# Both openings of a two-layer diffusion trunk reordered, and the prompts' FFT on mirrored halves

## The chip, the cores and the metric

One Trainium2 chip; the program runs on 8 of its cores, each working on its own data with no exchange between them. The even cores (0, 2, 4, 6) each compute one latent sequence of 1024 tokens ("latents", group S); the odd cores each compute eight prompts of 256 tokens ("prompts", in two groups P and Q of four). The metric is the device time in microseconds (us) of the slowest core, from the host's view; lower is better. All times of one core are counted from its first instruction.

## The reference

Two layers, on context tokens (prompts) and latent tokens with the same weights. Each layer is x + gate * mixer(RMSNorm(x) * (1 + scale) + shift), and shift, scale and gate come from SiLU(cond) @ w_mod + b_mod. Layer 0's mixer is a Hyena branch (what the change touches) and a differential attention; layer 1's is a grouped-query attention.

```
def hyena_filters(length, w1, b1, freq, w2, b2, w3):
    ...                                     # z: position features of each tap
    hid = jnp.sin(fr * (z @ w1 + b1))
    hid = jnp.sin(fr * (hid @ w2 + b2))
    filt = (hid @ w3).reshape(length, HY_ORDER, 2, HY_CH)
    return filt * window[:, None, None, :]

def bidir_long_conv(z, k_fwd, k_bwd, skip):
    kc = jnp.concatenate([k_fwd, jnp.zeros_like(k_fwd[:1]), k_bwd[:0:-1]], axis=0)
    spec = jnp.fft.rfft(z, n=2 * length, axis=1) * jnp.fft.rfft(kc, axis=0)[None]
    y = jnp.fft.irfft(spec, n=2 * length, axis=1)[:, :length]
    return y + z * skip

def even_mixer(...):
    hy_u, hy_g, q, k, v, df_g = jnp.split(h @ w_in, EV_SPLITS, axis=-1)
    z, g1, g2 = jnp.split(short_conv(hy_u, conv_w, conv_b), 3, axis=-1)
    for o, g in enumerate((g1, g2)):
        z = g * bidir_long_conv(z, filt[:, o, 0], filt[:, o, 1], skip[o])
    y_a = z * jax.nn.silu(hy_g)
```

## The kernel before

Every core runs one hand-written instruction list per engine: PE (TensorE), DVE (VectorE), ACT (ScalarE), POOL (GpSimd, which issues the weight loads) and SP (SyncE, which issues the x tiles and tables). Engines meet through counting semaphores. The order on each engine is written out by hand. No scheduler moves anything: what an engine waits for holds up all that stands behind it.

**Latents, opening.** A small network of two sine layers makes the filter's hidden features. Each layer is worked in two halves of 512 taps: PE matmul (L866), four DVE operations that make the argument (L2346 to L2355), ACT sine (L1906). The matrix w3 is needed as sums and differences (`w3sd`), which POOL makes (four operations, L1503). Then a table `FRONT`, the same for PE, DVE and ACT, sets the rest. "T" k (8 of them, L817) applies w3 to 128 taps for both orders, and DVE multiplies by the window (L2322) that ACT made (L1829). "X" k takes two 128-token tiles of x: ACT squares and sums them (L1738), takes Ln and Exp for the inverse root (L1847, L1850) and scales the tile (L1746); PE transposes it (L756) and ACT copies the result out (L1763, `first_raw`). "M" f is a quarter of the modulation vectors (L737), from a 1 MB piece of w_mod that POOL loads (L1445) into one of two buffers. "K" (4 of them, L837) is a quarter of the filter's spectrum by a 32-matmul transform each, "H" applies scale and shift to the transposed x. Behind the table stands the input projection with the short convolution (`conv`, L959), 16 channel chunks of 128 channels.

**Prompts, opening.** The same parts for a filter of 256 taps: sine layers, taps (`taps_of`), spectrum (`filter_spectrum`, L915, with three one-row matmuls L919 for the skip term, whose three parts POOL makes in `skip_rows`), modulations, tile scaling on DVE (L2195), and the first two conv chunks (`conv_first`, L799) ahead of `conv`.

**Prompts, layer 0.** `conv` runs 16 chunks for a group of 1024 tokens. Chunks 0 to 11 give z, g1 and g2 (ACT L1931 and L1937, DVE L2403 and L2410, a transpose on PE L944 copied out by DVE L2418); chunks 12 to 15 are the gates (ACT Silu L1942, DVE L2424). Then `fft_p` runs the table `FFT_P`: "F" is a forward transform for one order and half of the sequences (PE L1059, 32 matmuls; ACT cast L1987; DVE products L2491 twice and sum L2494), "I" an inverse (L1074 for the first order, L1080 for the second, DVE L2507), and "R" a ride: a late modulation (L737) and a quarter of the q projection (L1092), which does not depend on the transforms.

## Time and profile before

| what | us |
|---|---|
| median of 3 runs (lowest to highest) | 752.73 (751.12 to 754.52) |
| profiled execution, device time | 752.15 |
| its span, slowest core (core 7, prompts) | 749.9 |
| latents: cores 0, 2, 4, 6 | 747.6, 745.6, 749.2, 748.9 |
| prompts: cores 1, 3, 5, 7 | 745.4, 738.9, 743.2, 749.9 |
| core 7, from its first to its last instruction: PE busy | 681.6 (91%) |

The time of an execution is the slowest core's span and 2.25 us around it. The two kinds of core end within 0.7 us of each other (749.9 and 749.2), on different programs. A row of the timeline is: start, duration, engine, line, operation, output and inputs, shape, count, and in brackets the idle time ahead of it with what ended it. The granted clock is 1.00 where TensorE ran at the higher of its two levels for as long as the row says.

### The profile page before, as it was taken

To read this page: it belongs to the slowest core of one execution; us is meant where nothing else is said; L and a number is where in the kernel's file an instruction comes from. 1 tells how busy PE (TensorE), PEld (TensorE's weight loads), DVE (VectorE), ACT (ScalarE), POOL (GpSimd) and SP (SyncE) were. 2 spreads that over 40 slices of the span, in tenths; PEclk is the share of its full clock that TensorE was granted. 3 is DMA by queue.
4 is the path that set the end of the run, shared out by engine and by line. 5 is a ranking of instruction groups with operands and counts; after the bars stand their busy time and mean duration, and the time that the engine had idled before them with its cause. 6 is when DMAs were issued, how large, how long until landed. Compare 5 with 4: busy or idle time off the path is not lost.

```text
span 749.9 us, 14376 instructions; the slowest of 8 cores (738.9 to 749.9 us)
## 1 busy us (share of the span) xinstructions
PE 681.6 (91%) x4852; PEld 392.2 (52%) x4852; DVE 457.1 (61%) x818; ACT 440.2 (59%) x912; POOL 118.8 (16%) x111
## 2 busy tenths in 40 slices
PE   1599999999899989999999999998989999898895
PEld 0244544466476645444576766446445644563552
DVE  2746865887358866749844588536506653570586
ACT  3634597423379756654534796788355549844562
POOL 2400100101304400100112054010034400000000
PEclk9999999999999999999999999999999999999999
DMA  7996994553720244636638202365720005475023
GB/s 257 167 172 154 213 202 69 99 111 77 140 107 3 38 76 85 115 55 113 93 90 171 99 3 52 66 139 129 155 48 10 2 6 89 99 192 184 1 85 144
DMA packets 32330, 77.03 MB, mean 103 GB/s; under 512 B 3481, under 2 KB 15386, under 8 KB 31868
## 3 DMA queue, kind: packets, MB, share of 16 engines
q0 software_dynamic: 14512, 44.83, 35.9%
q1 hardware_dynamic: 17136, 30.68, 11.5%
q8 instruction: 43, 0.70, 0.4%
q10 hardware_dynamic: 604, 0.53, 0.2%
q14 instruction: 35, 0.29, 0.1%
HBM read 99.88 MB, written 20.97 MB: 161 GB/s over the span
## 4 chain that ended last, share of the span: by engine, by line
PE 67%; ACT 11%; DVE 11%; issue 5%; DMA 4%; SPq 1%; DVEq 0%; ACTq 0%; POOLq 0%
PE pball L1092 13%; PE pball L959 13%; PE pball L1338 13%; PE pball L1183 5%; PE pball L1228 4%; PE pball L1294 3%; ACT sb_region L2005 3%; PE pball L1215 3%; ACT sb_region L2008 3%; DVE sb_region L2491 3%; PE pball L1059 2%; PE pball L756 2%; PE pball L1074 2%; ACT sb_region L2042 2%; DMA sb_x<-x_first 2%
## 5 line engine op out<-in xcount | busy, mean ns | idle before, releaser
L2100 ACT ACTIVATE sb_region<-pball 128x1024 bf16<-128x1024 f32 x64 | 64.2, 1018 | 29.7 <-PE pball L1215 29.4
L1092 PE MATMUL pball<-sb_hT,sb_wbuf 128*128 128x512 bf16 x288 | 66.4, 379 | 2.2 <-DVE sb_gate_bc L2838 1.4
L1092 PE MATMUL pball<-sb_region,sb_wbuf 128*128 128x512 bf16 x288 | 66.1, 379 | 0.0
L1883 ACT ACTIVATE sb_ring<-sb_x 128x1024 bf16<-128x1024 f32 (+1 forms) x32 | 33.2, 1039 | 27.2 <-DVE sb_x L2860 22.1
L1338 PE MATMUL pball<-sb_wide,sb_ybuf 128*128 128x256 bf16 (+1 forms) x256 | 46.8, 326 | 1.2 <-DVE sb_ybuf L2816 0.9
L1931 ACT COPY sb_region<-pball 128x512 f32<-128x512 f32 x48 | 26.9, 580 | 33.4 <-PE pball L959 22.8
L2491 DVE TENSOR_TENSOR sb_region<-sb_region,sb_spec 128x2048 bf16<-128x2048 bf16 x32 | 37.8, 1222 | 12.9 <-ACT sb_region L1987 10.9
L1092 PEld LDWEIGHTS pball<-sb_hT,sb_wbuf 128*128 128x128 bf16 x288 | 27.3, 98 | 34.1 <-issue 3.9
L2403 DVE SCALAR_TENSOR_TENSOR sb_region<-sb_region,sb_vA 128x1024 f32<-128x1024 f32 x24 | 30.8, 1284 | 21.2 <-ACT sb_region L1937 21.2
L1092 PEld LDWEIGHTS pball<-sb_region,sb_wbuf 128*128 128x128 bf16 x288 | 27.5, 98 | 31.0
L2027 ACT ACTIVATE sb_region<-pball 128x512 bf16<-128x512 f32 x40 | 23.1, 599 | 33.0 <-PE pball L1092 32.9
L1987 ACT CAST sb_region<-pball 128x1024 bf16<-128x1024 f32 x32 | 30.5, 1023 | 12.9 <-PE pball L1059 9.1
L1294 PE MATMUL pball<-sb_region 128*128 128x130 bf16 x512 | 35.3, 221 | 1.3 <-DVE sb_ring L2786 0.7
L2860 DVE TENSOR_TENSOR sb_x<-pball,sb_x 128x512 f32<-128x512 f32 x52 | 35.5, 682 | 0.6 <-PE pball L1338 0.6
L1294 PEld LDWEIGHTS pball<-sb_region 128*128 128x128 bf16 x512 | 31.2, 98 | 3.0 <-issue 2.7
L2410 DVE SCALAR_TENSOR_TENSOR sb_region<-sb_region,sb_vA 128x1024 bf16<-128x1024 f32 x24 | 30.8, 1284 | 2.5
L1338 PEld LDWEIGHTS pball<-sb_wide,sb_ybuf 128*128 128x128 bf16 x256 | 23.8, 98 | 15.3 <-issue 2.6
L2076 ACT COPY sb_ring<-pball 128x256 f32<-128x256 f32 x32 | 11.7, 373 | 33.0 <-DVE sb_ybuf L2507 12.7
L1937 ACT ACTIVATE sb_region<-sb_region,sb_vB,sb_vA 128x1024 f32<-128x1024 f32 x24 | 29.8, 1241 | 2.2
L1338 PE MATMUL pball<-sb_third,sb_ybuf 128*128 128x512 bf16 x128 | 30.3, 380 | 0.0
L959 PE MATMUL pball<-sb_region,sb_wbuf 128*128 128x512 bf16 x128 | 30.3, 395 | 0.0
L1338 PE MATMUL pball<-sb_spec,sb_ybuf 128*128 128x512 bf16 x128 | 30.2, 379 | 0.0
(233 smaller groups left out, 1452.5 us busy)
## 6 DMA issues: line engine op xcount, KB each, us to landing
sb_wbuf<-ev_w_in POOLq DMA_DIRECT2D x20, 512.0 KB, 9.5
y_p<-sb_x SPq DMA_DIRECT2D x16, 512.0 KB, 4.0
sb_wbuf<-od_w_in POOLq DMA_DIRECT2D x14, 512.0 KB, 5.7
sb_ring<-ev_w_in POOLq DMA_DIRECT2D x12, 512.0 KB, 7.5
sb_x<-x_first SPq DMA_DIRECT2D x8, 512.0 KB, 11.8
sb_x<-w_mod_first POOLq DMA_DIRECT2D x4, 1024.0 KB, 19.4
sb_x<-x_second SPq DMA_DIRECT2D x8, 512.0 KB, 5.3
sb_modw<-w_mod_late POOLq DMA_DIRECT2D x8, 512.0 KB, 5.1
```

The costliest lines, as they stand in the source:

```text
L959: mm = te.matmul(pb[b], wb[:, kc, c2 * 128:(c2 + 1) * 128], xT[:, kc, tb * 512:(tb + 1) * 512], start=(kc == 0), stop=(kc == 7))
L1092: mm = te.matmul(pb[b], wb[:, kc, c2 * 128:(c2 + 1) * 128], HT(*a.tag)[:, kc, tb * 512:(tb + 1) * 512], start=(kc == 0), stop=(kc == 7))
L1183: mm = te.matmul(pb[b][:, 0:256], HT(g, l)[:, kc, n * 128:(n + 1) * 128], wb[:, kc, :], start=(kc == 0), stop=(kc == 7))
L1294: mm = te.matmul(pb[b][:, c:c + 130], E[e % 8][:, col:col + 128], a.Va[:, kt, kv, :], start=(u, b) not in opened, stop=last, skip_group_ch ...
L1338: mm = te.matmul(pb[b][:, c0 % 512:c0 % 512 + n], ybuf[:, kc, t * 128:(t + 1) * 128], w[:, kc, :], start=(kc == 0), stop=(kc == 7))
L1883: ac.activation(junk[:, c0:1024], x_of[g][:, t, c0:1024], AF.Square, accum_out=ss[:, t:t + 1]).then_inc(*done("ada_act", (g, l + 1, "sq", t)))
L1987: ac.copy(Xp[n % 2][:, c], pball[:, b * 512:(b + 2) * 512].rearrange("p (s c) -> p s c", s=2)).then_inc(*done("fft_act", (g, "x", o, sp, j ...
L2100: ac.activation(E[i % 8], pball[:, b * 512:(b + 2) * 512], AF.Exp, scale=a.scale).then_inc(*done("att_act", (a.tag, "E", i)))
L2403: ve.scalar_tensor_tensor(U, rw[:, :, 0:hy.seglen], vA[:, 88 + cc:89 + cc], U, ALU.mult, ALU.add).then_inc(*done("conv_dve", (g, "U1", cc)))
L2410: ve.scalar_tensor_tensor(dst, rw[:, :, 2:2 + hy.seglen], vA[:, 112 + cc:113 + cc], U, ALU.mult, ALU.add).then_inc(*done("conv_dve", (g, " ...
L2491: ve.tensor_tensor(prod[:, q], X, by, ALU.mult).then_inc(*done("fft_dve", (g, "prod", o, sp, j)))
L2860: ve.tensor_tensor(x_of[g][:, t, c], pb[b], x_of[g][:, t, c], ALU.add).then_inc(*done("wout_dve", (g, l, "x", t, i)))
```

## The change

**Latents, opening.** (1) The four w3 sums and differences go from POOL to DVE, behind `sine_argument` of the halves that end the chain. (2) A sine of one column (`first_sine`) stands ahead, so that its table is loaded early. (3) The squares of x tiles 0 and 1 (`front_square`) stand on ACT ahead of the last two sines, and wait for those tiles. (4) One table becomes three, `FRONT_PE`, `FRONT_DVE` and `FRONT_ACT`; the x tiles are scaled on DVE and no longer on ACT; Ln and Exp are done for a pair of tiles. M0 and M1 stand behind X6, M2 and M3 behind K1. (5) The four w_mod pieces get a buffer each; POOL holds their loads until x tiles 3, 5 and 7 have landed. (6) The exponentials of the attention's lambda go to the end.

**Prompts, opening.** `first_sine`; the skip rows on DVE, at partitions 0, 32 and 64 of one 65-row operand, so that one matmul replaces three; taps ahead of the scaling of tiles 0 to 3; the second order's spectrum, the last two modulations and `conv_first` (now in four parts of two chunks of the contraction) interleaved.

**Prompts, FFT.** The short convolution writes the first half of a sequence's tokens reversed, so two DVE operations of half the width replace one in chunks 0 to 7. DVE makes sum and difference of the mirrored halves (`folded`: two 128x2048 operations at chunk 9 for the first order, two 128x1024 operations behind each first-order inverse for the second). A forward transform then needs one matmul where it took two, for all of both orders. The first order's forward transforms, with their casts, products and sums, go into the gate chunks 12 to 15 (`FIRST_F`). Q's squares go from P's conv to the rides of P's FFT, and its inverse roots to that stage's end. Two tables (FhalfP, FmirrorP) are loaded on SP behind the spectrum's last matmul.

```diff
-                first_w = [x_buf[1][:, 2 * (f if role == "prompts" else 2 + f % 2):...] for f in range(4)]
+            if role == "latents":
+                first_w = [x_buf[1][:, c:c + 2, :]... for c in (4, 6)] + [RV(off, [16, 256], BF16) for off in (32768, OFF_ZP)]
...
-                FRONT = ([("M", 0)] + [("T", kt) for kt in range(4)] + [("X", 0)] + [("T", 4), ("T", 5)] + [("X", 2)] +
-                         [("M", 1), ("T", 6), ("T", 7), ("X", 4), ("K", 0), ("X", 6), ("M", 2), ("K", 1), ("M", 3), ("H", 0),
-                          ("K", 2), ("K", 3)])
+                FRONT_PE = [("T", 0), ("T", 1), ("T", 2), ("X", 0), ("T", 3), ("T", 4), ("X", 2), ("T", 5), ("T", 6), ("X", 4),
+                            ("T", 7), ("K", 0), ("X", 6), ("M", 0), ("M", 1), ("K", 1), ("M", 2), ("M", 3), ("K", 2), ("K", 3)]
...
-            FFT_P = [("R", 0, 0), ("F", 0, 0), ("R", 1, 0), ("F", 0, 1), ("R", 2, 0), ("R", 3, 0), ("I", 0, 0), ("R", 4, 0),
-                     ("I", 0, 1), ("F", 1, 0), ("R", 5, 0), ("F", 1, 1), ("R", 6, 0), ("I", 1, 0), ("R", 7, 0), ("I", 1, 1)]
+            FIRST_F = {12: (0, 0), 13: (0, 1), 14: (1, 0), 15: (1, 1)}
+            FFT_P = [("I", 0, 0), ("R", 0, 0), ("I", 0, 1), ("R", 1, 0), ("F", 1, 0), ("R", 2, 0), ("F", 1, 1), ("R", 3, 0),
+                     ("R", 4, 0), ("I", 1, 0), ("R", 5, 0), ("I", 1, 1), ("R", 6, 0), ("R", 7, 0)]
...
-                                    for s_ in range(2):
-                                        for kk in range(2):
-                                            mm = te.matmul(pb[b + s_], FfP[:, kk, r * 128:(r + 1) * 128],
-                                                           HY[g].zT[:, kk, 2 * sp + s_, :], start=(kk == 0), stop=(kk == 1))
+                        for s_ in range(2):
+                            mm = te.matmul(pb[b + s_], FhalfP[:, r * 128:(r + 1) * 128],
+                                           z_part(g, o, c)[:, 2 * sp + s_, :], start=True, stop=True)
...
-                            for i in range(3):
-                                mm = te.matmul(pb[b], ones_b[0:1, :], skip3[:, i, o * 512:(o + 1) * 512],
+                            mm = te.matmul(pb[b], ones_b[0:65, :], skip_parts[:, o * 512:(o + 1) * 512], start=False, stop=True)
...
-                    if role == "latents" and f >= 2:
-                        pool.wait_ge("mod_pe", (0, 2 * (f - 2)))
+                    if role == "latents":
+                        pool.wait_ge(f"ld_x{(3, 5, 7, 7)[f]}", "first")
...
+                    first_sine()
+                    sine("S", 0, 0)
+                    sine("S", 0, 1)
+                    setup()
+                    front_square(0, junk)
+                    sine("S", 1, 0)
+                    front_square(1, junk)
+                    sine("S", 1, 1)
...
+                        if what == "X":
+                            for t in (k, k + 1):
+                                dve.wait_ge("ada_act", (g, 0, "rs", k))
+                                ve.tensor_scalar(xn_of(g, 0, t), x_of[g][:, t, :], rs_of[g, 0][:, t:t + 1], None,
+                                                 ALU.mult).then_inc(*done("ada_dve", (g, 0, "xn", t)))
...
+                            for o, d in {(0, 1): ((0, 0), (0, 1)), (1, 0): ((1, 0),), (1, 1): ((1, 1),)}.get((lay, tb), ()):
+                                ve.tensor_tensor(w3sd[:, o, d, :], w3f[:, o, 0, :], w3f[:, o, 1, :],
+                                                 ALU.subtract if d else ALU.add).then_inc(*done("filt_dve", ("w3", o)))
...
+                        if g != "S" and cc == 9:
+                            ve.tensor_tensor(z_sum, hy.zT[:, 1], hy.zT[:, 0], ALU.add)
+                            ve.tensor_tensor(hy.zT[:, 0], hy.zT[:, 1], hy.zT[:, 0], ALU.subtract)
...
+                            for c, op in ((1, ALU.add), (0, ALU.subtract)):
+                                ve.tensor_tensor(HY[g].zT[:, c, two, :], z_halves[:, 1], z_halves[:, 0], op)
```

How the instructions stand in a row, first on PE in the latents' opening, behind the second sine layer's matmuls. L737 is a modulation, L817 a T, L756 the transposes of a pair of tiles, L837 half of a K. Before:

```order
L866 MATMUL pball<-sb_hT,sb_third 64x512 x2
L737 MATMUL pball<-sb_sc,sb_x 128x2 x32
L817 MATMUL pball<-sb_wide,sb_third 128x512
...
L817 MATMUL pball<-sb_wide,sb_third 128x512 x13
L756 MATMUL pball<-sb_ident_b,sb_region 128x128 x16
L817 MATMUL pball<-sb_wide,sb_third 128x512 x8
L756 MATMUL pball<-sb_ident_b,sb_region 128x128 x16
L737 MATMUL pball<-sb_sc,sb_x 128x2 x32
L817 MATMUL pball<-sb_wide,sb_third 128x512 x8
L756 MATMUL pball<-sb_ident_b,sb_region 128x128 x16
L837 MATMUL pball<-sb_region,sb_ring 128x512 x16
```

After, where the lines are L758 (modulation), L841 (T), L777 (transposes) and L861 (K):

```order
L890 MATMUL pball<-sb_hT,sb_third 64x512 x2
L841 MATMUL pball<-sb_wide,sb_third 128x512
...
L841 MATMUL pball<-sb_wide,sb_third 128x512 x9
L777 MATMUL pball<-sb_ident_b,sb_region 128x128 x16
L841 MATMUL pball<-sb_wide,sb_third 128x512 x8
...
L841 MATMUL pball<-sb_wide,sb_third 128x512 x4
L861 MATMUL pball<-sb_region,sb_ring 128x512 x16
L861 MATMUL pball<-sb_ybuf,sb_ring 128x512 x16
L777 MATMUL pball<-sb_ident_b,sb_region 128x128 x16
L758 MATMUL pball<-sb_sc,sb_x 128x2 x64
```

M0 and M1 have left the stretch ahead of K0 and stand behind X6; the T's and X's are spread more evenly. On ACT of the same cores, from the sines on (L1906 sine, L1738 square, L1746 scaling; ld_x0 is the landing of x tile 0). Before:

```order
L1906 ACTIVATE sb_hT<-sb_region 64x512 [waits filt_dve] x2
L1711 ACTIVATE sb_sc<-sb_vA 128x8 [waits set_dve]
L1712 ACTIVATE sb_sc<-sb_vA 128x8
L1906 ACTIVATE sb_third<-sb_region 64x512 [waits filt_dve] x2
L1716 ACTIVATE sb_lamt<-sb_lamt 1x2 [waits set_dve]
L1829 ACTIVATE sb_spec<-sb_gate_bc,sb_vB 128x512 [waits ada_dve,ld_dl]
L1829 ACTIVATE sb_spec<-sb_gate_bc,sb_vB 128x512 x3
L1738 ACTIVATE sb_gate_bc,sb_ss_S<-sb_x 128x1024 [waits ld_x0]
L1847 ACTIVATE sb_rs_S<-sb_ss_S,sb_epsc 128x1 [waits ada_act]
L1850 ACTIVATE sb_rs_S<-sb_rs_S 128x1 [waits ada_act]
L1746 ACTIVATE sb_region<-sb_x,sb_rs_S 128x1024 [waits ada_act]
```

After (L1918 `first_sine`, L1924 sine, L1749 square, L1862 and L1865 Ln and Exp of a pair):

```order
L1918 ACTIVATE sb_first_exp<-sb_epsc 128x1 [waits set_dve]
L1924 ACTIVATE sb_hT<-sb_region 64x512 [waits filt_dve] x2
L1722 ACTIVATE sb_sc<-sb_vA 128x8 [waits set_dve]
L1723 ACTIVATE sb_sc<-sb_vA 128x8
L1749 ACTIVATE sb_gate_bc,sb_ss_S<-sb_x 128x1024 [waits ld_x0,ada_dve]
L1924 ACTIVATE sb_third<-sb_region 64x512 [waits filt_dve]
L1749 ACTIVATE sb_gate_bc,sb_ss_S<-sb_x 128x1024 [waits ld_x1,ada_act]
L1924 ACTIVATE sb_third<-sb_region 64x512 [waits filt_dve]
L1845 ACTIVATE sb_spec<-sb_gate_bc,sb_vB 128x512 [waits ld_dl]
L1845 ACTIVATE sb_spec<-sb_gate_bc,sb_vB 128x512 x3
L1862 ACTIVATE sb_rs_S<-sb_ss_S,sb_epsc 128x2 [waits ada_act]
L1865 ACTIVATE sb_rs_S<-sb_rs_S 128x2 [waits ada_act]
```

The last two sines now stand behind squares that wait for x tiles; the scaling has left ACT. Last, PE of the prompts from the last conv chunks into the FFT of a group. Before (L959 conv, L1059 forward):

```order
L959 MATMUL pball<-sb_hT,sb_wbuf 128x512 x32
L959 MATMUL pball<-sb_hT,sb_ring 128x512 x64
L737 MATMUL pball<-sb_sc,sb_modw 128x2 x16
L1092 MATMUL pball<-sb_hT,sb_wbuf 128x512 x8
L1059 MATMUL pball<-sb_region,sb_wide 128x512 x16
```

After (L1000 conv, L963 forward, L1103 first-order inverse):

```order
L1000 MATMUL pball<-sb_hT,sb_ring 128x512 x16
L963 MATMUL pball<-sb_ybuf,sb_wide 128x512 x2
L963 MATMUL pball<-sb_region,sb_wide 128x512 x2
L1000 MATMUL pball<-sb_hT,sb_ring 128x512 x16
L963 MATMUL pball<-sb_ybuf,sb_wide 128x512 x2
L963 MATMUL pball<-sb_region,sb_wide 128x512 x2
L1103 MATMUL pball<-sb_region,sb_wide 128x512 x16
L758 MATMUL pball<-sb_sc,sb_modw 128x2 x16
L1120 MATMUL pball<-sb_hT,sb_wbuf 128x512 x8
```

Four forward matmuls stand behind each gate chunk, and the stage behind conv begins with an inverse.

## Rows read from the trace of the kernel before

**Rows 1.** Span and mean granted clock of the three cores that end last.

```profile
core 4: 749.2 us, clock 0.958
...
core 6: 748.9 us, clock 0.956
core 7: 749.9 us, clock 0.989
```

**Rows 2.** Timeline of core 4 (latents), sine chain: start, duration, engine, line, operation.

```profile
19.57 1.28 ACT L1906 ACT_TABLE_LOAD   x1 [19.57 <-DVE sb_region L2355]
...
23.17 5.62 DVE L2352 TENSOR_SCALAR sb_region<-sb_region 64x512 f32<-64x512 f32 x1
23.58 4.92 POOL L1503 TENSOR_TENSOR sb_wide<-sb_region 64x512 bf16<-64x512 f32 x4
...
32.23 0.42 DVE L2352 TENSOR_SCALAR sb_region<-sb_region 64x512 f32<-64x512 f32 x1
```

**Rows 3.** Timeline of PE, core 6, at the modulation ahead of the first T.

```profile
36.76 0.99 PE L737 MATMUL pball<-sb_sc,sb_x 128*128 128x2 bf16 x32 [4.92 <-DMA sb_x<-w_mod_first]
```

**Rows 4.** Timeline of PE, core 4, from the first T to conv.

```profile
39.35 0.61 PE L817 MATMUL pball<-sb_wide,sb_third 64*128 64x512 bf16 x1
...
45.70 4.87 PE L817 MATMUL pball<-sb_wide,sb_third 64*128 64x512 bf16 x11
...
72.35 4.74 PE L837 MATMUL pball<-sb_region,sb_ring 128*128 128x512 bf16 x15 [0.22 <-issue]
...
85.08 0.85 PE L756 MATMUL pball<-sb_ident_b,sb_region 128*128 128x128 bf16 x8 [4.54 <-ACT sb_region L1746]
...
114.84 2.54 PE L959 MATMUL pball<-sb_hT,sb_wbuf 128*128 128x512 bf16 x11
```

**Rows 5.** Windows, core 4: length, then PE, PEld, DVE, ACT, POOL busy.

```profile
39.00:72.00 33.00, 26.05 (x134) 11.29 (x133) 19.12 (x20) 27.19 (x45) 3.63 (x6) 1.00 0.65 139
```

**Rows 6.** Lines, ACT of core 4, 39:90: busy, mean ns, idle.

```profile
L1746 ACT ACTIVATE sb_region<-sb_x,sb_rs_S 128x1024 bf16<-128x1024 f32 x8 | 9.2, 1148 | 0.7
```

**Rows 7.** DMA issues, KB, us to landing: core 4 at 16.6.

```profile
sb_x<-x_first SPq DMA_DIRECT2D x1, 512.0 KB, 10.3
```

**Rows 8.** The same: core 4 at 22.8, core 7 at 8.3 and 24.5.

```profile
sb_x<-x_first SPq DMA_DIRECT2D x1, 512.0 KB, 34.8
...
sb_x<-x_first SPq DMA_DIRECT2D x2, 512.0 KB, 12.9
...
sb_x<-w_mod_first POOLq DMA_DIRECT2D x2, 1024.0 KB, 24.6
```

**Rows 9.** Lines of DVE, core 7, 20 to 65 us.

```profile
L2195 DVE TENSOR_SCALAR sb_region<-sb_x,sb_rs_P 128x1024 bf16<-128x1024 f32 x8 | 7.1, 950 | 3.7 <-ACT sb_rs_P L1790 3.7
```

**Rows 10.** Timeline of PE, core 7 (prompts), from the spectrum to conv.

```profile
44.36 1.46 PE L919 MATMUL pball<-sb_ybuf,sb_ones_b 1*128 1x512 bf16 x3
...
52.99 5.67 PE L799 MATMUL pball<-sb_hT,sb_wbuf 128*128 128x512 bf16 x16
58.49 1.74 PE L737 MATMUL pball<-sb_sc,sb_x 128*128 128x2 bf16 x64
...
65.05 3.62 PE L959 MATMUL pball<-sb_hT,sb_wbuf 128*128 128x512 bf16 x16
```

**Rows 11.** Timeline of PE, core 3 (prompts), at the start of conv.

```profile
56.60 1.67 PE L959 MATMUL pball<-sb_hT,sb_wbuf 128*128 128x512 bf16 x7
```

**Rows 12.** Lines of core 7, 109 to 165 us (P's FFT).

```profile
L2491 DVE TENSOR_TENSOR sb_region<-sb_region,sb_spec 128x2048 bf16<-128x2048 bf16 x16 | 18.9, 1222 | 6.4 <-ACT sb_region L1987 5.4 <-DVE sb_region L2494 1.0
...
L1059 PE MATMUL pball<-sb_region,sb_wide 128*128 128x512 bf16 x64 | 14.5, 379 | 0.0
...
L1080 PE MATMUL pball<-sb_wide,sb_region 128*128 128x256 bf16 x64 | 7.3, 272 | 1.8 <-DVE sb_region L2494 1.8
...
L2424 DVE TENSOR_TENSOR sb_region<-sb_region 128x512 bf16<-128x512 bf16 x8 | 3.4, 426 | 6.2 <-ACT sb_region L1942 6.1
```

**Rows 13.** The page of core 7, costliest groups: the short convolution on DVE.

```profile
L2403 DVE SCALAR_TENSOR_TENSOR sb_region<-sb_region,sb_vA 128x1024 f32<-128x1024 f32 x24 | 30.8, 1284 | 21.2 <-ACT sb_region L1937 21.2
```

339 lines of the change are left out of this document (188 added, 151 removed).

## The prediction

> **What bounds the kernel now.** I read the spans of the cores first. The time is the slowest core's, and two different programs end together: core 7 (prompts) at 749.9 us, cores 4 and 6 (latents) at 749.2 and 748.9 [rows 1]. So the change gains only as much as the lesser of what it gains on the two. The profiled execution took 752.15 us, which is core 7's span and 2.25 us around it, and lies 0.6 us under the median of 752.73; sums below are made against spans, and 2.25 is added at the end. On the prompts PE is busy for 91% of the span (table), so what counts there is PE work taken away and PE idle time closed. On the latents the opening is a chain of hand-overs, read from the timeline: the sine chain up to the first T at 39.35 us, the T stage up to the first K at 72.35, the K stage up to conv at 114.84 on core 4 [rows 4]. From there to the end core 4 needs 749.2 - 114.84 = 634.4 us, and nothing of the change touches that stretch. On the prompts a lead won before conv lasts: core 3 starts conv at 56.60 [rows 11], 8.45 us ahead of core 7's 65.05 [rows 10], and its span (738.9 in the table) is 11 shorter. I take 1 for 1 on both kinds.
>
> **Latents, sine chain.** A table load of 1.28 us stands between the first argument and its sine; loaded early, it is gone: -1.28. The third argument operation took 5.62 us where its twin took 0.42, and it ran while POOL worked 4.92 us on w3 [rows 2]; with those four off POOL, DVE is not held: -5.2. The w3 work now costs DVE time between the halves; the nearest row is the 128x1024 operation of two inputs at 1.28 [rows 13], so about 0.65 for one of 512, and two of the four stand ahead of the last sine: +1.3, between 0 (hidden in sine waits) and 2.6. M0 stood ahead of the first T and took 0.99 [rows 3]: -1.0. That makes 39.35 - 6.2 = 33.2 on core 4.
>
> The Trainium skill has a rule on this row (SBUF — State Buffer, section Who interferes with whom): DVE and GpSimd share a port pair as an exclusive lock, and the later one is blocked for the whole instruction. The trace agrees (5.62 beside 4.92). By the rule all of the 5.2 goes; if it were only that DVE waited for something else, the sum would be 5 us worse.
>
> A new wait enters: the last two sines stand on ACT behind the squares of tiles 0 and 1, and T waits for the last sine. Tile 0 was issued at 16.66 and landed 10.3 later [rows 7], at 26.95 on core 4; tile 1 follows 1.5 us later when nothing else loads (tiles of core 7 [rows 8] came at such a pace), and the w_mod loads now wait until tile 3 is in. So square 1 ends near 28.5 + 1.2 = 29.7, ahead of the last argument at about 31: no cost on core 4. Cores 0 and 6 load some 2 us later; core 6 had its first T behind M0, at 37.8, after a wait of 4.92 us for the w_mod piece [rows 3], which leaves the path. I take 35 there: a gain of 2.8 on core 6 against 6.2 on core 4.
>
> **Latents, T stage (33.0 us, 39.35 to 72.35).** PE was busy for 26.05 of 33.00 [rows 5]; of this M1 is 1.0, which moves behind X6. The 7 us of idle time lie ahead of the transposes, which wait for ACT's scaling (as the 4.54 in [rows 4] does). ACT was busy 27.19 of 33 and gives up 8 scalings of 1.15 = 9.2 us [rows 6], and half of the Ln and Exp. They go to DVE, which was busy 19.12 [rows 5] and gets 6 scalings ahead of K0 at 0.68 to 0.95 (8 in 7.1 us on core 7, [rows 9]): 19.12 + 5.7 = 24.8. So PE bounds, at 25.0, with DVE right behind it; hand-overs between two engines that are so close leave some idle time. I take 28 for the stage: -5, between -8 (PE floor) and -2 (DVE's queue holds the transposes up).
>
> **Latents, K stage (42.5 us).** X6 waited 4.54 us for ACT's scaling [rows 4] and as it goes on 2.1 more; with the tiles scaled long before, these 6.6 go. M0 and M1 come in: +2.0. H now waits for M3 and stands behind K2 on DVE, with K3 behind it; 31 and more matmuls of K3 cover its DVE time. Small waits near M2 and M3 (0.4, 0.7, 0.9 before) stay or grow by 1. Net -4, between -6 and -1. The first 15 matmuls of K0 took 4.74 us, where 16 at full pace take 3.62 [rows 4, 10]: TensorE is slow for the first microseconds and this I keep.
>
> Sum: core 4 15.2, so conv at 99.6 and the end at 734.0. Core 6: 2.8 + 5 + 4 = 11.8, and 0.6 for a K stage that was longer by some 1.5: 748.9 - 12.4 = 736.5. All four w_mod pieces (12.3 us each when two follow one another, [rows 8]) have time: the first issues near 32, the last lands near 70, and M3 is wanted near 82.
>
> **Prompts, opening.** Three one-row matmuls take 1.46 us on PE [rows 10]; they become one, for each of four parts: 4 x 0.97 = -3.9 at that pace. 16 conv matmuls took 5.67 where 16 take 3.62 at full pace [rows 10]. But modulations 2 and 3 (58.49) need pieces of w_mod; the two, issued at 24.5, took 24.6 us (median, [rows 8]), and the last was there at about 52. POOL's loads are one queue of 1 MB pieces, so they don't come much sooner. Behind the last piece stand 32 modulation matmuls (0.9), their DVE work and a last conv_first part (about 3.5): conv can start at about 56.5. So core 7 gains 8 (to 65.05 - 8 = 57), between 2 and 9; the cores that were ahead gain less, and don't end last. The skip rows and windows on DVE lie in waits for matmuls.
>
> **Prompts, FFT, twice (P and Q).** Removed: 32 of 64 forward matmuls, 128x512 at 3.62 / 16 = 0.226 issue to issue (with the tail; 0.2165 without): -6.9 a group. The 1.8 us wait for the last sum ahead of L1080 [rows 12] goes too, since a ride more stands there. Added: in each gate chunk DVE has two gate products of 0.43, two of 1.22 and a sum of 1.22 [rows 12], 4.5 us, and PE has 16 + 4 matmuls, 4.3: DVE ends about 1 us late over four chunks, and the first inverses wait for it, 1 to 3 us. Halves of the short convolution and the fold of z lie where DVE had 21.2 us idle in this line [rows 13]. The two folds behind each inverse (128x1024, half of a 1.22) delay the second order's forward by 1.2 us, which a ride covers. Net per group -6.9 - 1.8 + 1..4 = -4.7 to -7.7: -9.4 to -15 for both, and I take -12.
>
> Core 7: 749.9 - 8 - 12 = 729.9. So the latents bind, core 6 at 736.5; with 2.25 us, 738.7, and I say **738.5 us**.
>
> **The rivals.** (a) The prompts bind. The opening gains only 2, since the w_mod queue sets it, and DVE, late in the gate chunks, leaves 9.4 of the FFT: 749.9 - 11.4 + 2.25 = 740.8; with no gain in the opening 742.8. For: the loads keep PE busy with nothing; against: PE was slow, not idle, in 52.99 to 58.66. (b) The latents gain half. The x tiles land as before, the last at 22.8 + 34.8 = 57.6 [rows 8]; ACT's sines then wait for tiles, and w_mod pieces 2 and 3, issued behind tile 7, land at 57.6 + 24.6 = 82, about when they are wanted. The sine chain gains 0 to 3, the stages 5 to 6: 748.9 - 7 + 2.25 = 744. For: three 512 KB tables share the DMA engines with the tiles; against: the w_mod loads that competed now wait. The Trainium skill names a trap here (SBUF — State Buffer, section SBUF: two separate sides): loads issued on the GpSimd queue starve while DVE runs an operation that takes both ports, and scalings may be such. By that page it adds up to 8 x 0.95 = 7.6 us to the pieces, which is then a wait of as much at M2: 751; no row here shows such a starving. (c) Little changes: one core of either kind gains nothing (a sine chain held by its tiles, with a DVE-bound T stage): 749 to 756. (d) Slower: TensorE stays slow through the K stage. With its work cut up differently the 128 matmuls of K0 to K3 and 32 of conv could run at about 0.43 us as the T stage did (11 in 4.87 [rows 4]) and not at 0.22: 160 x 0.21 = 34 us against a gain of 15, so 749.2 + 19 + 2.25 = 770; it decides against the change from 75 slow matmuls on. Against: in the trace before the first 15 matmuls of K0 took 4.74 us in all [rows 4], so the slow pace ended within them. (e) More: T stage at PE's floor and the sine chain at 31 on every core: 733 or less.
>
> **Numbers.** The forecast (734 to 741): 0.48. (a) 740 to 743: 0.13. (b) 741 to 748: 0.15. (e) under 734: 0.10. (c) 0.08. (d) 0.06. The range of 8 in 10 takes in the forecast, (a), (b) and the upper half of (e): 731 to 748. A measurement of this kernel tells about 0.5% from no change, 3.8 us: faster 0.86, within it 0.08, slower 0.06.
>
> **What would show it.** On the latents: no DVE operation of over 1 us in the sine chain; first T at 33 on core 4 and 35 on core 6; K0 at 61 to 63; no wait over 1 us ahead of X6; conv at 100 to 102.5. On the prompts: conv of core 7 near 57; 32 forward matmuls a group; conv and FFT of P together, 65.05 to 164.1 before (99 us), now 92 to 94. The latents' spans should be the largest. It is wrong if the first T waits on ACT for x tiles, if M2 or M3 wait for a load, if the granted clock or the pace of K0 to K3 falls, or if the stretch behind conv, 634 us on core 4, gets longer.

## The result and the profile after

| | before | changed |
|---|---|---|
| median (lowest to highest), us | 752.61 (751.12 to 754.52) | 741.67 (740.77 to 742.95) |
| ratio, 95% interval | | 0.9859 (0.9835 to 0.9884) |
| profiled execution | 752.15 | 742.95 |
| spans of the latents, cores 0, 2, 4, 6 | 747.6, 745.6, 749.2, 748.9 | 739.4, 736.9, 741.8, 734.7 |
| spans of the prompts, cores 1, 3, 5, 7 | 745.4, 738.9, 743.2, 749.9 | 736.6, 732.0, 738.7, 741.5 |

In a few executions (one of the changed kernel, 781.07 us) the cores of one die had a much lower granted clock, 0.89 to 0.91 in that one, and took far longer; they are left out of all numbers here. The kernel is 10.6 us faster (1.41%). The forecast was 738.5 us, in a range of 731 to 748: the time is in the range, but just outside the likeliest case's own band (734 to 741), where rivals (a) and (b) had theirs. 14 us of gain were forecast and 10 to 11 came.

Where the time went, by stage, from the PE timelines of the profiled executions. Each number is the mean over the four cores of a kind, in us.

| latents | before | changed | | prompts | before | changed |
|---|---|---|---|---|---|---|
| first argument to first T | 22.2 | 16.0 | | start of conv | 61.5 | 55.5 |
| first T at | 39.2 | 32.6 | | conv of P | 52.3 | 57.8 |
| T stage (first T to K0) | 32.8 | 28.2 | | FFT stage of P | 47.1 | 39.5 |
| K stage (K0 to conv) | 43.1 | 43.2 | | projection of P | 33.3 | 34.8 |
| conv at | 115.1 | 104.0 | | conv and FFT of Q | 109.2 | 105.8 |

So the latents gained 11.1 us ahead of conv, all of it in the sine chain and the T stage. The prompts gained 6.0 ahead of conv, 2.2 in P's conv and FFT and 3.4 in Q's. Not all of it reached the end. The latents' mean span fell by 9.6 us (747.8 to 738.2): on the mean the stretch behind conv grew by 1.5, on core 4 by 3.1 (634.4 to 637.5). The prompts' fell by 7.2 of 11.7: 1.6 went in P's projection, which on core 7 ran at a granted clock of 0.95 where it had 1.00, 0.9 in Q's, and the rest elsewhere.

The chain of operations that had the 5.62 us row [rows 2], in the timeline of DVE and ACT on core 4 of the changed kernel (start, duration, engine, line, operation; in brackets the idle time ahead):

```profile
22.50 0.68 DVE L2389 SCALAR_TENSOR_TENSOR sb_region<-sb_region 64x512 f32<-64x512 f32 x1
23.11 1.28 DVE L2400 TENSOR_TENSOR sb_wide<-sb_region 64x512 bf16<-64x512 f32 x2
...
25.93 0.42 DVE L2386 TENSOR_SCALAR sb_region<-sb_region 64x512 f32<-64x512 f32 x1
```

```profile
25.60 1.06 ACT L1749 ACTIVATE sb_gate_bc<-sb_x 128x1024 bf16<-128x1024 f32 x1 [0.61 <-DMA sb_x<-x_first]
...
27.23 0.63 ACT L1924 ACTIVATE sb_third<-sb_region 64x512 bf16<-64x512 f32 x1 [0.48 <-DVE sb_region L2389]
```

No operation is stretched, the table load is gone from the chain, and square 0 waits 0.61 us for its tile and costs the sine behind it nothing (that sine waits for DVE). The same core's PE from the last T to conv, which answers to [rows 4]:

```profile
57.51 1.88 PE L841 MATMUL pball<-sb_wide,sb_third 64*128 64x512 bf16 x4
60.09 6.04 PE L861 MATMUL pball<-sb_region,sb_ring 128*128 128x512 bf16 x16 [0.69 <-DVE sb_region L2358]
65.96 3.62 PE L861 MATMUL pball<-sb_ybuf,sb_ring 128*128 128x512 bf16 x16
69.94 1.05 PE L777 MATMUL pball<-sb_ident_b,sb_region 128*128 128x128 bf16 x16 [0.37 <-DVE sb_x L2367]
70.83 0.94 PE L758 MATMUL pball<-sb_sc,sb_x 128*128 128x2 bf16 x32
73.40 0.94 PE L758 MATMUL pball<-sb_sc,sb_x 128*128 128x2 bf16 x32 [1.62 <-DVE sb_x L2367]
74.20 5.30 PE L861 MATMUL pball<-sb_region,sb_ring 128*128 128x512 bf16 x16
79.33 3.62 PE L861 MATMUL pball<-sb_ybuf,sb_ring 128*128 128x512 bf16 x16
83.37 1.74 PE L758 MATMUL pball<-sb_sc,sb_region 128*128 128x2 bf16 x64 [0.42 <-DVE sb_x L2367]
86.71 6.37 PE L861 MATMUL pball<-sb_region,sb_ring 128*128 128x512 bf16 x16 [1.61 <-DVE sb_x L2367]
92.92 3.62 PE L861 MATMUL pball<-sb_ybuf,sb_ring 128*128 128x512 bf16 x16
```

X6's wait of 4.54 us is down to 0.37. But the first half of K0, K1 and K2 takes 6.04, 5.30 and 6.37 us where 16 matmuls at full pace take 3.62. A matmul of 512 columns takes 0.216 us at TensorE's upper level (2.4 GHz) and 0.427 at the lower (1.2 GHz), so here 33 of the 128 matmuls of K0 to K3 ran slowly. Over the four cores there are 9 to 19 such matmuls before (mean 14) and 21 to 35 after (mean 29). Ahead of each slow start of K1 and K2 stands a wait, and modulation matmuls only two columns wide. Windows of the same core (start and end, length, busy time of PE, PEld, DVE, ACT and POOL, granted clock, DMA share, GB/s) show the lower level there:

```profile
40.00:50.00 10.00, 8.17 (x35) 3.71 (x34) 9.77 (x12) 9.25 (x18) 2.71 (x5) 1.00 1.04 170
...
70.00:80.00 10.00, 8.38 (x100) 4.82 (x101) 2.91 (x6) 2.92 (x4) 0.00 (x0) 0.83 0.32 81
80.00:90.00 10.00, 7.97 (x86) 4.00 (x85) 5.21 (x8) 1.67 (x2) 0.00 (x0) 0.78 0.23 54
```

The 1.00 of the T stage (first row) isn't to be trusted. The trace of this core has no record of its clock before a rise at 65.0 us, inside K0, and the T matmuls (0.42 us from one to the next) and the first 12 of K0 run at the pace of the lower level; there the level is read from the pace. The same holds for the 1.00 in [rows 5].

Nor is 29 a fixed property of this order. Six other kernels below have the same order of the K stage, and their mean count of slow matmuls is 17.5 to 31.5 and the stage 40.7 to 43.3 us long (mean of all seven 42.3). The lowest of them, f_split_only, runs the same program on the latents' cores as the changed kernel. K1 and K2 began slowly in 46 of the 56 cases, and at full pace in ten behind the same waits, as here on core 4 of f_split_only:

```profile
86.69 3.61 PE L861 MATMUL pball<-sb_region,sb_ring 128*128 128x512 bf16 x16 [1.61 <-DVE sb_x L2365]
```

Why those ten did is open.

PE of a prompts core (core 1) where the first order's forward now stands and behind it:

```profile
107.43 0.59 PE L963 MATMUL pball<-sb_ybuf,sb_wide 128*128 128x512 bf16 x2
107.86 0.59 PE L963 MATMUL pball<-sb_region,sb_wide 128*128 128x512 bf16 x2
108.30 3.62 PE L1000 MATMUL pball<-sb_hT,sb_ring 128*128 128x512 bf16 x16
...
113.71 3.61 PE L1103 MATMUL pball<-sb_region,sb_wide 128*128 128x512 bf16 x16 [0.93 <-ACT sb_region L1936]
...
125.08 1.93 PE L963 MATMUL pball<-sb_region,sb_wide 128*128 128x512 bf16 x8
128.02 0.54 PE L758 MATMUL pball<-sb_sc,sb_modw 128*128 128x2 bf16 x16 [1.01 <-ACT sb_region L1936]
...
130.14 2.00 PE L963 MATMUL pball<-sb_region,sb_wide 128*128 128x512 bf16 x8
133.51 0.54 PE L758 MATMUL pball<-sb_sc,sb_ring 128*128 128x2 bf16 x16 [1.36 <-ACT sb_region L1936]
...
144.69 3.65 PE L1108 MATMUL pball<-sb_wide,sb_region 128*128 128x256 bf16 x32 [1.09 <-ACT sb_ybuf L1990]
```

A gate chunk is 4.3 us and has no wait in it on this core, so DVE keeps up; the first inverse behind them waits 0.93 us, for an ACT cast. In the FFT stage a forward is 8 matmuls in 1.9 us, and the ride behind it waits 1.01 and 1.36 us: all four pairs of banks are taken, and ACT's casts (L1936, 1.03 each, four a forward) free them one by one (the bracket names this cast; that it frees a bank is read from the code). The 1.8 us wait of [rows 12] is gone, as forecast, and four shorter ones (4.4 us in all) are there.

### The profile page after: what moved, and what is told of

Read it like the earlier page. It is cut to its first block, busy times and chain, and to the rows that moved or that the text cites. A ratio compares the mean times of both kernels' runs of the same rounds, so it can differ in the third digit from the quotient of the medians.

```text
span 741.5 us, 14281 instructions; the slowest of 8 cores (732.0 to 741.8 us)
## 1 busy us (share of the span) xinstructions
PE 665.1 (90%) x4780; PEld 384.2 (52%) x4780; DVE 469.9 (63%) x851; ACT 442.2 (60%) x913; POOL 112.3 (15%) x107
## 3 DMA queue, kind: packets, MB, share of 16 engines
q1 hardware_dynamic: 17424, 30.94, 11.7%
## 4 chain that ended last, share of the span: by engine, by line
PE 65%; ACT 12%; DVE 9%; DMA 8%; issue 5%; ACTq 1%; DVEq 0%; POOL 0%; POOLq 0%
PE pball L1120 13%; PE pball L1000 13%; PE pball L1366 12%; PE pball L1211 6%; PE pball L1256 4%; DMA sb_ring<-ev_w_in 3%; PE pball L1322 3%; ACT sb_region L2023 3%; PE pball L1243 2%; DMA sb_wbuf<-ev_w_in 2%; ACT sb_region L2026 2%; PE pball L1103 2%; PE pball L963 2%; ACT sb_region L2060 1%; PE pball L1269 1%
## 5 line engine op out<-in xcount | busy, mean ns | idle before, releaser
L1896 ACT ACTIVATE sb_ring<-sb_x 128x1024 bf16<-128x1024 f32 (+1 forms) x32 | 33.3, 1041 | 27.3 <-DVE sb_x L2919 22.1
L1953 ACT COPY sb_region<-pball 128x512 f32<-128x512 f32 x48 | 27.5, 583 | 31.0 <-PE pball L1000 28.2
L1120 PEld LDWEIGHTS pball<-sb_hT,sb_wbuf 128*128 128x128 bf16 x288 | 27.6, 98 | 33.3 <-issue 2.7
L1936 ACT CAST sb_region<-pball 128x1024 bf16<-128x1024 f32 x32 | 30.7, 1026 | 4.4 <-DVE sb_region L2435 2.9
L2826 DVE RECIPROCAL sb_small<-pball 128x6 f32<-128x6 f32 x32 | 6.1, 192 | 42.4 <-PE pball L1322 42.4
L1000 PE MATMUL pball<-sb_region,sb_wbuf 128*128 128x512 bf16 x128 | 30.7, 398 | 0.0
L1366 PE MATMUL pball<-sb_third,sb_ybuf 128*128 128x512 bf16 x128 | 30.3, 380 | 0.0
L1366 PE MATMUL pball<-sb_spec,sb_ybuf 128*128 128x512 bf16 x128 | 30.3, 379 | 0.0
L1000 PE MATMUL pball<-sb_hT,sb_ring 128*128 128x512 bf16 x128 | 29.6, 386 | 0.0
## 6 DMA issues: line engine op xcount, KB each, us to landing
sb_x<-x_first SPq DMA_DIRECT2D x8, 512.0 KB, 11.7
```

Of the source, the lines that this page charges most:

```text
L1000: mm = te.matmul(pb[b], wb[:, kc, c2 * 128:(c2 + 1) * 128], xT[:, kc, tb * 512:(tb + 1) * 512], start=(kc == 0), stop=(kc == 7))
L1120: mm = te.matmul(pb[b], wb[:, kc, c2 * 128:(c2 + 1) * 128], HT(*a.tag)[:, kc, tb * 512:(tb + 1) * 512], start=(kc == 0), stop=(kc == 7))
L1366: mm = te.matmul(pb[b][:, c0 % 512:c0 % 512 + n], ybuf[:, kc, t * 128:(t + 1) * 128], w[:, kc, :], start=(kc == 0), stop=(kc == 7))
L1896: ac.activation(junk[:, c0:1024], x_of[g][:, t, c0:1024], AF.Square, accum_out=ss[:, t:t + 1]).then_inc(*done("ada_act", (g, l + 1, "sq", t)))
L1936: ac.copy(Xp[j][:, c], pball[:, b * 512:(b + 2) * 512].rearrange("p (s c) -> p s c", s=2)).then_inc(*done("fft_act", (g, "x", o, sp, j, c)))
```

## The experiments

Theory at this point: (A) the latents' K stage gained nothing because TensorE ran slowly in it, after waits that the new order made; (B) the prompts' forward transforms gained less than their matmuls because ACT's casts stand bare; (C) the two programs end together, so neither alone shows. The latents' and the prompts' cores run different programs on different data, so most kernels carry one edit to each, and each is read from its own cores. "Mean span" is over the four cores of a kind and all of a kernel's executions; for the kernel before it is 748.4 to 749.3 (latents) and 744.7 to 745.8 (prompts), for the changed one 737.4 and 736.9. Stage lengths are from one profiled execution of each kernel, means over its four cores.

**One program at a time.** The changed latents' code with the prompts' code of before, and the reverse.

> The latents' program of the changed kernel beside the prompts' program of the kernel before. Theory (two programs that end together, and nothing passes between them): latents' spans as in the changed kernel, 735 to 742, first T at 32 to 34, conv at 102 to 107; prompts' spans as before, 739 to 750, so the time stays near 751 and the verdict is the same. Rival (the cores share more than the chip's supply, and the prompts' loads or clock gain from the latents' quieter opening): prompts' spans fall by over 3 us on the average and the time is 747 or less.

Measured: 746.9 us, ratio 0.9926 (0.9907 to 0.9946). Latents' mean span 737.3, as in the changed kernel; prompts' 743.4, where 19 executions of the kernel before beside this run gave 745.8. The rival's 3 us aren't there, but 2.4 are, and that is more than the scatter explains (the four executions of this kernel have means of 742.3 to 744.4, the 19 of the kernel before 743.8 to 748.7). The time was 4 us below the 751 expected for two reasons. The latents no longer set the maximum over eight cores: in the kernel before their slowest core is at 751.3 (mean), the prompts' at 748.7. And the prompts' own slowest core came down to 745.2.

> The latents' program of the kernel before beside the changed prompts' program. Theory: latents as before, 745 to 749 with conv at 114 to 117; prompts 732 to 741.5; time about 750. Rival (the prompts' conv at 55 to 57, 5 to 10 us earlier, is owed to the latents, which load less in their opening): prompts' conv moves back by over 2 us.

Measured: 750.98 us, ratio 0.9985 (0.9965 to 1.0006): the prompts' whole gain, mean span 734.4 (11 us less), doesn't show in the time, since the latents stay at 746.8. That again is 2.5 us less than in the 19 executions of the kernel before (749.3), with the latents' program as it was. conv starts at 57.3 (mean) against 55.5 beside the changed latents, 1.8 us later, just short of the rival's 2; in latents_only the prompts' old program, beside the changed latents, had conv at 59.8 where the kernel before has 61.5. Single cores differ by more than that (54.9 to 59.3), so neither theory nor rival is settled. (C) holds in that neither part alone brings the time down by what it gains. But the two programs aren't independent: with the other kind of core changed, each unchanged program was 2.4 to 2.5 us shorter. No trace here shows by what.

**Scaling back on ACT; the first order's forward back in the FFT stage.**

```
-  DVE: ve.tensor_scalar(xn_of(g, 0, t), x_of[g][:, t, :], rs...)      (latents)
+  ACT: ac.activation(xn_of(g, 0, t), x_of[g][:, t, :], AF.Identity, scale=rs...)
-  FIRST_F = {12: (0, 0), 13: (0, 1), 14: (1, 0), 15: (1, 1)}          (prompts)
+  FIRST_F = {}      and the order FFT_P of the kernel before
```

> The changed kernel with one part undone in each program. Latents: the x tiles are scaled on ACT again, in pairs. Theory (ACT's scaling held the transposes, and DVE has room): 8 x 1.15 us come back to ACT, first T to K0 goes from 28 to 31 or 32 us and conv moves from about 104 to 107 or 108; rival (DVE is what bounds the T stage now, since it was busy for 9.7 of 10 us there): it gets shorter, 26 us or less, and conv is at 102. Prompts: the halved forward transforms stay, but the first order's stand in the FFT stage again and not in the gate chunks. Theory (in the gate chunks DVE and ACT have room for them, and what is left waits for casts): conv takes 53 us and the FFT stage 43 to 45, in sum 96 to 98 against 96 in the changed kernel; rival (DVE's 4.5 us for a gate chunk of 4.3 us of matmuls paces them): the sum is 94 or less.

Measured: ratio 0.9954 (0.9936 to 0.9972). Latents: T stage 30.3 us against 28.2, K stage 43.3, conv at 108.0. So the move of 9.2 us of ACT work to DVE is worth 2.1 us, not the whole 4.6 that the T stage gained; about 1 us of the rest is M1, which left the stage, and no run splits what remains. 1.7 of the 4.0 us at conv are a later first T (34.3). Prompts: conv 53.2 and FFT 48.2, 101.4 in sum, against 99.5 before. I had expected 96 to 98. **Halving the matmuls alone makes this stretch longer.** PE's busy time in the FFT stage fell by 5.7 us on core 1 and its length grew by 0.6; the waits of that core's PE over conv and FFT:

```profile
PE pball L758 <- ACT sb_region L1940: 3.5, 3, 1.4
PE pball L1108 <- DVE sb_region L2438: 3.2, 2, 2.0
PE pball L963 <- DVE sb_ring L2562: 0.8, 2, 0.5
PE pball L1103 <- ACT sb_ybuf L1994: 0.7, 1, 0.7
```

(columns: who waits, for whom, us in total, times, longest). Half is ACT's casts, half DVE's products and folds. The kernel before had one wait of 1.8 us there.

**The fourth corner: full forward transforms, in the gate chunks; M0 and M1 in the T stage.**

```
-  ("X", 2), ("T", 5), ("T", 6), ("X", 4), ("T", 7), ("K", 0), ("X", 6), ("M", 0), ("M", 1), ("K", 1)
+  ("X", 2), ("T", 5), ("M", 0), ("T", 6), ("X", 4), ("T", 7), ("M", 1), ("K", 0), ("X", 6), ("K", 1)
-  mm = te.matmul(pb[b + s_], FhalfP[:, r * 128:(r + 1) * 128], z_part(g, o, c)[:, 2 * sp + s_, :], ...)
+  for kk in range(2): mm = te.matmul(pb[b + s_], FfP[:, kk, ...], HY[g].zT[:, kk, 2 * sp + s_, :], ...)
   (and no folds, one operation per short convolution, the old inverse table)
```

> Latents: M0 and M1 move from behind X6 into the T stage (behind T5 and T7). Theory (in the K stage M1 waits 1.6 us for a bank that DVE frees, and the pause lets TensorE fall to its low pace): K0 to conv falls from 43.2 to 39 or 40 us with 15 slow matmuls in K0 to K3 where the changed kernel had 21 to 35, while the T stage takes 1 us more, 29 us; rival (slow pace follows any short wait and K1 or K2 has others): 43 again. Prompts: the forward transforms use both halves again (two matmuls where the change has one, no folds), but stand where the change puts them. It is the other corner of a square: before 99.3 us for P's conv and FFT stage; halved alone 100.9; both 96.1. Theory (moving the first order's part pays, halving pays nothing since casts and products pace the stage): 96 to 97.5; rival (matmuls count as soon as they stand in the gate chunks): 99 or more.

Measured: ratio 0.9908 (0.9877 to 0.9939). Prompts: conv 60.0 and FFT 38.8, 98.8 in sum. With this the square of P's conv and FFT stage (us, means over four cores) is complete:

| | forward in the FFT stage | first order's forward in the gate chunks |
|---|---|---|
| two matmuls | 99.5 (before) | 98.8 |
| one matmul (halves) | 101.4 | 97.3 (changed; 96.0 in prompts_only) |

Neither edit pays alone (-0.7, +1.9); together they pay 2.2 to 3.4. Q's conv and FFT say the same: 109.2 before, 110.4 with halves alone, 109.2 with the move alone, 105.8 with both. I had expected the move alone to pay 2 to 3, and it paid 0.7: the rival's 99 was nearly right. Here PE's waits on core 1 come to 0.8 us, so matmuls count, and with halves the casts do. The gain needs fewer matmuls where there is other matmul work that covers the casts.

Latents: T stage 29.6, K stage 38.6, conv at 100.7. The 4.6 us in the K stage are 1.7 of modulations moved out, 1.0 less idle time (M1's wait of 1.62 is gone, others grew), and fewer slow matmuls (20 for 29, 1.9). K2 still started slowly behind M3 on all four cores; 20 slow matmuls are also what this order's neighbours show by themselves (17.5 to 31.5), so only the first two terms are owed to the edit for sure.

**Filling the K stage's waits with matmuls.** Six behind M0 and eight behind M3, into a bank that is free; their output is not used.

```
                             first_mods(k, b)
+                            for _ in range({0: 6, 3: 8}.get(k, 0)):
+                                te.matmul(pb[b + 1], ident_b[:], fab[0][:, 0, 0, :], start=True, stop=True)
```

The forward in four pieces (G, one pair of halves each), used here and in three other runs:

```
+            FFT_P = [("I", 0, 0), ("R", 0, 0), ("I", 0, 1), ("R", 1, 0), ("G", 0, 0), ("R", 2, 0), ("G", 0, 1), ("R", 3, 0),
+                     ("G", 1, 0), ("R", 4, 0), ("G", 1, 1), ("R", 5, 0), ("I", 1, 0), ("R", 6, 0), ("I", 1, 1), ("R", 7, 0)]
```

> Latents: behind M0 six and behind M3 eight matmuls of 512 columns into an unused bank; their output counts for nothing. They fill the waits ahead of M1 and of K2. Theory (pauses of 1.6 us in which PE does only narrow matmuls bring the slow start of K1 and K2): slow matmuls in K0 to K3 fall from 29 (mean) to 18 or fewer, K0 to conv 41 us or less although 14 matmuls are added; rival: the slow matmuls stay (25 or more) and the stage grows by 1 to 3 us to 44 to 46. Prompts: split forward as before, spans 730 to 733.

Measured: 736.07 us, ratio 0.9787 (0.9752 to 0.9822). PE of core 4:

```profile
72.40 1.46 PE L873 MATMUL pball<-sb_region,sb_ident_b 128*128 128x512 bf16 x6
74.16 0.94 PE L758 MATMUL pball<-sb_sc,sb_x 128*128 128x2 bf16 x32 [0.30 <-DVE sb_x L2367]
74.96 3.61 PE L861 MATMUL pball<-sb_region,sb_ring 128*128 128x512 bf16 x16
78.41 3.62 PE L861 MATMUL pball<-sb_ybuf,sb_ring 128*128 128x512 bf16 x16
82.44 1.74 PE L758 MATMUL pball<-sb_sc,sb_region 128*128 128x2 bf16 x64 [0.42 <-DVE sb_x L2367]
84.04 1.89 PE L873 MATMUL pball<-sb_region,sb_ident_b 128*128 128x512 bf16 x8
85.79 3.61 PE L861 MATMUL pball<-sb_region,sb_ring 128*128 128x512 bf16 x16
```

K1 and K2 start at full pace (3.61 for 5.30 and 6.37). On all four cores both do, eight starts of eight, where 46 of 56 were slow without the filling, and the trace of core 4 has no fall of the granted clock between 66.2 and 172 us. So (A) is shown in kind: it was the pace, and filling the waits keeps it. Its size is less sure. Slow matmuls fell from 29 to 10 and the K stage from 43.2 to 39.1 us, with 14 matmuls more in it, against the changed kernel's profile; against f_split_only, which differs from this kernel by the 14 matmuls alone, it is 17.5 to 10 and 40.7 to 39.1 us. The filling is worth 1.6 to 4.1 us of this stage. The latents' mean span says 2.6 (735.6 to 733.0), and the intervals of the two ratios overlap (0.9787 and 0.9839).

**w3 back on POOL; forward in four pieces.**

```
-  DVE: ve.tensor_tensor(w3sd[:, o, d, :], w3f[:, o, 0, :], w3f[:, o, 1, :], ...)   in the sine chain
+  POOL: the same four, ahead of its w_mod loads
```

> Latents: the w3 sums and differences are made on POOL again, now ahead of its loads. Theory (a POOL operation that reads SBUF holds DVE's): one DVE argument operation takes 3 to 6 us again and the first T is 3 to 5 us later, at 36 to 38; rival (the stall was a matter of its place only, and the work hides behind the second layer's waits): the first T moves by under 1 us. Prompts: the second order's forward is cut into four pieces with a ride between each two. Theory (with half the matmuls the four casts of 1.03 us for each forward stand bare, and the rides behind wait for a bank, 1.0 and 1.4 us): both waits go, the FFT stage of 39 us is 36.5 to 37.5, for both groups; rival (DVE's products pace it, so the wait only moves to the inverses): the stage stays at 38.5 or more.

Measured: ratio 0.9827 (0.9799 to 0.9854). Latents: first argument to first T 16.9 us, first T at 34.0. With w3 on DVE, the eight kernels with the w_mod loads held gave 15.0 to 17.2 us (16.0 in the changed kernel, 17.2 in latents_only), mean 16.0. DVE and POOL of core 4:

```profile
21.94 0.80 DVE L2387 TENSOR_SCALAR sb_region<-sb_region 64x512 f32<-64x512 f32 x1
22.85 1.29 DVE L2390 TENSOR_SCALAR sb_region<-sb_region 64x512 f32<-64x512 f32 x1
24.24 1.56 DVE L2393 SCALAR_TENSOR_TENSOR sb_region<-sb_region 64x512 f32<-64x512 f32 x1
```

```profile
21.20 5.73 POOL L1515 TENSOR_TENSOR sb_wide<-sb_region 64x512 bf16<-64x512 f32 x4 [20.50 <-DMA sb_region<-hy_w]
```

Three DVE operations took 0.80, 1.29 and 1.56 us instead of 0.42, 0.42 and 0.68: 2.1 us lost, not 5.2, and the four operations that DVE no longer does (2.6 us) pay for it. The engines did hold each other up, but which engine does w3 is worth about 0.9 us. Prompts: FFT stage 37.3 (P) and 36.1 (Q) against 39.0 and 38.0 in prompts_only; both waits for casts gone, mean span 732.1. (B) is shown for 1.7 to 1.9 us a group. In their place PE now waits for the late pieces of w_mod in P's FFT, 1.4 to 2.4 us on each core here, which is what to go for next.

**w_mod loads not held; skip matmuls three times.**

```
-                        pool.wait_ge(f"ld_x{(3, 5, 7, 7)[f]}", "first")                (latents)
+                        if r % 2 == 0:                                               (prompts)
+                            for _ in range(2): te.matmul(pb[b], ones_b[0:65, :], skip_parts[...], start=True, stop=True)
```

> Latents: POOL issues the first two w_mod loads at once and does not hold them until x tiles 3 and 5 have landed (the third and fourth wait only for their buffers). Theory (4 MB of weights would share the DMA engines with the x tiles, and squares and sines wait for tiles 0 and 1): tiles land 3 us and more later, first argument to first T takes 19 us or more (16.0 in the changed kernel, 22.2 before), T to K0 grows too; rival (the tiles were issued first and are served first): within 1 us of the changed kernel. Prompts: two extra 65-row matmuls ahead of each of the four parts with a skip term, so that PE does as many matmuls there as before the change. Theory (weights set the start of conv, PE has slack): conv starts within 1.5 us of the changed kernel's 53.7 to 56.8; rival (PE sets it): 3 us and more later.

Measured: ratio 0.9955 (0.9931 to 0.998). Latents: first T at 44.2 us, 11.6 later than in the changed kernel, and conv at 115.1, which is where the kernel before had it. ACT of core 4 (the first row is square 0):

```profile
37.92 1.06 ACT L1750 ACTIVATE sb_gate_bc<-sb_x 128x1024 bf16<-128x1024 f32 x1 [7.52 <-DMA sb_x<-x_first]
...
38.98 0.61 ACT L1925 ACTIVATE sb_third<-sb_region 64x512 bf16<-64x512 f32 x1
```

Tile 0 took 21.5 us from issue, against 9.4 in the changed kernel and 10.3 before [rows 7], where POOL's loads happened to be issued at 22 us, behind a wait for w3 (here at 11 us, ahead of the tiles). With the squares ahead of the sines, this order of loads decides the whole opening. Prompts: conv starts at 55.6 (mean) in spite of eight extra matmuls, against 55.5. The skip edit's PE time was slack. In the changed kernel's core 7 the last piece of w_mod landed at 50.5, its matmuls began at 50.74 and conv at 54.98.

**Full rows under the T's.** Ahead of each T matmul (64 rows of the array) one of 128 rows into the same bank, overwritten by it.

```
+                                    te.matmul(pb[b + d], ident_b[:], ring[0][:, 0:512], start=True, stop=True)
```

> Latents: ahead of each T matmul, which uses 64 rows of the array, a 128-row matmul of 512 columns writes the same bank and is overwritten; its output counts for nothing. The T stage ran at about 0.40 us per matmul before and after the change. Theory 1 (TensorE is at its low level there because little of the array works, and full rows raise it): T matmuls fall to about 0.22 us, K0 starts at full pace, and T stage takes 28 to 30 us in spite of 32 more matmuls. Theory 2 (it is a matter of pauses, or of time): pace stays at 0.4, the stage takes 28 + 32 x 0.4 = 40 us, less what idle time takes up (5): 35 or more. Prompts: the second order's forward cut into four pieces, as in an earlier run: conv and FFT stage 94 us for P.

Measured: ratio 0.9977 (0.9943 to 1.001); T stage 34.6, 44.0, 44.0 and 34.8 us on cores 0, 2, 4, 6. On cores 2 and 4 each matmul kept its slow pace throughout, 0.54 us from one to the next (0.42 without the full rows: alternating the two kinds costs about 0.1 a matmul). On cores 0 and 6 the pace changed in mid-stage from 0.54 to 0.32; core 0:

```profile
52.80 0.61 PE L842 MATMUL pball<-sb_ring,sb_ident_b 128*128 128x512 bf16 x1
53.34 0.42 PE L843 MATMUL pball<-sb_wide,sb_third 64*128 64x512 bf16 x1
53.70 0.39 PE L842 MATMUL pball<-sb_ring,sb_ident_b 128*128 128x512 bf16 x1
```

In no run without these matmuls did a T leave the slow pace. So neither theory holds on all cores: with the full rows TensorE's level rose in the T stage on two cores of four, and they cost more than they give. Why two cores did and two didn't stays open. Prompts: conv and FFT of P 95.4 us, where 94 was expected.

**The parts together.**

> The parts that gained, put together: M0 and M1 in the T stage, eight matmuls of 512 columns behind M3 whose output counts for nothing, the second order's forward in four pieces. Theory (the two latents' edits remove different things, M1's wait and the slow start of K2): T to K0 29.6, K0 to conv 38.6 - 13 slow matmuls x 0.21 = 36 to 37, conv near 99; prompts as in the runs with split forwards, 727 to 732; time 734 to 736. Rival (one removes what the other does): K0 to conv 38 or more, time 736 to 738.

Measured: 737.0 us, ratio 0.9799 (0.9775 to 0.9824). T stage 29.6, K stage 37.2, conv at 100.9; first T at 34.0. T and K stages together are 66.8 us against 67.3 with the filling alone (28.2 + 39.1). The K stage came near the theory's 36 to 37, the time and conv at 100.9 are the rival's. So the two edits mostly remove the same thing, and no run tells this kernel from warm_k_f_split (736.07, the intervals overlap).

> The changed kernel with only the second order's forward cut into four pieces. Theory (two programs end together, so an edit of the prompts alone shows little): prompts 727 to 732, latents as in the changed kernel, 735 to 742, and the time is theirs, 740 to 741. Rival (the prompts set the time of the changed kernel): 737 or less.

Measured, this kernel (f_split_only): 739.63 us, ratio 0.9839 (0.9800 to 0.9878). Prompts' mean span 732.0, latents' 735.6, and the latents set the time. It is 1.5 us below the changed kernel by ratio, inside both intervals. Latents: T stage 28.2, K stage 40.7, conv at 101.9, from the same program that gave 28.2, 43.2 and 104.0 in the changed kernel's profile.

## Why the prediction was right, and where not

The time fell inside the range, but the two sums behind it were both too low. Here they are term by term on the cores for which they were made (us; forecast, then the profiled execution):

| core 4, latents | forecast | measured | | core 7, prompts | forecast | measured |
|---|---|---|---|---|---|---|
| sine chain | -6.2 | -7.4 | | opening | -8 | -10.1 |
| T stage | -5 | -4.9 | | conv and FFT of P | -6 | 0.0 |
| K stage | -4 | +1.7 | | conv and FFT of Q | -6 | -1.6 |
| behind conv | 0 | +3.1 | | everything else | 0 | +3.2 |
| span | 734.0 | 741.8 | | span | 729.9 | 741.5 |

Core 7 was worse off than its fellows, whose mean in P and Q is -2.2 and -3.4: it waited 2.2 us for a weight load at the end of P's FFT. The prompts' sum missed by 11.6 us and the time by only 3, because the prompts had been forecast 6.6 below the latents. That margin kept the forecast close, and not the account of the prompts; so far it was luck.

- **Sine chain, -6.2 on core 4 and -2.8 on core 6**: measured -7.4 and -5.3 (39.35 to 31.98, and 37.86 to 32.59). Right in sign and near in size; the mean of four cores was -6.6. Its working was partly wrong. The 5.2 us priced for taking w3 off POOL is what that one row lost, but the run with w3 on POOL, issued elsewhere, lost only 2.1 on DVE and about 0.9 in the chain. By the lock rule of the Trainium skill (SBUF — State Buffer, section Who interferes with whom) all of it should go with the change, and it did; but the size of such a stall follows from which operations overlap, not from the pair of engines. In [rows 2] DVE's operation is also recorded as starting first (23.17 against 23.58) and is yet the one that waited, through all four of POOL's, so the rows show that the two engines held each other up, but not that it is the later one that waits. "No cost on core 4" for the squares ahead of the sines held (0.61 us wait), and it rests on the hold of the w_mod loads, which I named but did not price: 11.6 us against loads issued at 11 us.
- **T stage, 33.0 to 28**: measured 32.8 to 28.2. Right. PE waits for DVE there by 0.7 to 1.1 us at each pair of tiles.
- **K stage, -4**: measured 0 (43.1 to 43.2), and -0.9 on the mean of the seven kernels with this order (42.3). This is the step of the latents' sum that failed. In the changed kernel the waits went as worked out (PE idle in it 8.8 us before, 4.9 after, so -3.9), and the modulations came in at +1.7. What was not in the sum were 15 more matmuls at the low level, +3.2 (the three make +1.0 where 0.1 was measured, which is as close as such counts come), and the text kept "the first 15 matmuls of K0" as the only slow ones. Rival (d) had the mechanism and put it at 34 us or nothing; it came to 3. Filling the waits took most of the pace's loss out: conv at 100.4, inside the 100 to 102.5 that were forecast; in f_split_only the unfilled order got there too, at 101.9.
- **Behind conv, "nothing of the change touches that stretch", 1 for 1**: this step failed too. The prediction named a longer stretch behind conv as a sign of being wrong, and on core 4 it grew from 634.4 to 637.5 (mean of the latents 632.7 to 634.2), while the prompts lost 4.5 us of their lead behind the changed stages. The stretch also varies by itself: 630.4 to 637.5 over the four cores of the changed kernel. What makes it vary, no run here isolates.
- **w_mod pieces in time, and the trap that the Trainium skill names for loads on the GpSimd queue (SBUF — State Buffer, section SBUF: two separate sides)**: the pieces issued from 30.5 us on landed 6 to 7 us apart on core 4, the last at 62.5, and M2 waited for no load. The 7.6 us priced for the trap did not come. But all four were issued by 40.5 us and the first scaling on DVE began at 42.4, so this trace doesn't put the trap to the test.
- **Prompts' opening, -8 on core 7**: measured -10.1 (65.05 to 54.98), -6.0 on the mean. Right for the reason given (the weights set it: the last piece landed at 50.5, and eight extra matmuls moved conv by 0.1); the "-3.9" for the skip matmuls was no term of it.
- **Prompts' FFT, -4.7 to -7.7 a group**: measured -2.2 and -3.4 in the changed kernel, -3.4 and -3.6 in prompts_only. This is the step of the prompts' sum that failed, and the largest miss of the prediction: 5.6 on the mean for both groups, and 1.6 on core 7, where 12 were taken. The term was mis-sized, and the mechanism behind it was the wrong one: I had DVE late in the gate chunks and the first inverses waiting for it by 1 to 3 us (the first waited 0.9, for ACT), and did not see that a forward of half the matmuls leaves ACT's four casts bare. Cutting it up gave back 1.7 to 1.9 a group. The "1.8 us wait goes" was right and covered by new ones.
- **Rival (a)**, that the prompts bind: half true. Their slowest core and the latents' ended within 0.5 us of each other, and for its reason in part, an FFT that gains less than its matmuls; but the opening gained in full. **Rival (b)**, that tiles land late, is what the run without the hold shows.
- **Which core ends last**: I took core 6 alone. Over the executions the latents' slowest core was at 740.5 and the prompts' at 740.0 (means), while the means over four cores were 737.4 and 736.9. With two programs that end together, the maximum over eight cores lies 3 to 4 us above a typical one, and it need not be the core that was summed: core 6 fell to 734.7, below its 736.5, and core 4 took over.

## What to carry to other kernels

Fewer matmuls pay only where something else on TensorE covers what the other engines do with their results: count the casts and products behind each piece before pricing the piece by its matmuls. Price a reordered stretch at both paces of TensorE, and look for waits and very narrow matmuls ahead of wide ones; some matmuls thrown away in such a wait can be worth more than they cost. Take a second profile before reading a stage to the microsecond: the same program's K stage was 43.2 us long in one and 40.7 in another. When work is put behind a load, the order of the loads is part of the edit.

## What the runs showed of the hardware that I had not expected

- TensorE's pace fell behind short waits: with waits of 1.6 us and 32 or 64 modulation matmuls of two columns ahead of it, a run of 16 matmuls took 5.1 to 6.5 us in the changed kernel, on seven starts of eight (granted clock 0.83 and 0.78 in the windows around two of them); with 1.5 and 1.9 us of 512-column matmuls put there, 3.61 on eight of eight. It isn't a fixed price: in seven kernels with the same order 46 of 56 starts were slow.
- The T matmuls on 64 rows came 0.42 us apart from the first to the last, on all latents' cores of every kernel without the full-row matmuls.
- POOL operations of 4.9 to 5.7 us beside DVE's cost DVE 5.2 us in one order (one operation stretched from 0.42 to 5.62) and 2.1 in another (three stretched by 0.4 to 0.9).
- Two 1 MB loads issued on POOL's queue at 11 us made the first 512 KB tile, issued on SyncE's at 16, land 21.5 us after its issue, where it took 9.4 with the loads held back.
